# Page numbers read ahead of the wait for a buffer, on SP's and POOL's queues

## The chip, the cores and the metric

The kernel runs on one core of one Trainium2 chip. The metric is the device time of one execution in microseconds (us), as the median of several runs. The engines of the core are TensorE (PE; its weight loads are PEld), VectorE (DVE), ScalarE (ACT), GpSimd (POOL) and SyncE (SP). Each engine takes its instructions in the order in which they are written. SP and POOL here do little else than wait for semaphores and issue DMAs, so that each of them is in effect a queue of transfers; the transfers of both run on the core's 16 DMA engines. Rows that name SPq or POOLq show the instructions of these queues themselves: register loads, register arithmetic, issues.

## The reference, cut to what matters

One step of a decoder layer, for a prompt of 1024 tokens and for 8 samples with 4 new tokens each. Only the attention of the samples bears on the change. Each sample has 4096 past tokens, whose keys and values lie in pages of 128 tokens, and a page table says which:

```
k_past = cache_k[page_table].reshape(db, past_len, N_HEADS, HEAD_DIM)   # 8 samples x 32 pages
v_past = cache_v[page_table].reshape(db, past_len, N_HEADS, HEAD_DIM)
sp = einsum('bqhd,bkhd->bhqk', q, k_past) * scale + d_new[..., None] + rev[:, :, None, :]
p  = softmax(concatenate([sp, sn], -1), -1)
out = einsum('bhqk,bkhd->bqhd', p[..., :n_past], v_past) + (the new tokens' part)
```

A page of keys is 128 x 512 float32, 256 KB, and so is a page of values. There are 256 pages in use, so 64 MB of keys and 64 MB of values are read in all. Around this stand the input projection, the causal attention of the prompt, a short convolution, the merge, cross attention and a mixture of 32 experts.

## The kernel before, in words

The past of the samples is worked off in 64 units (`NSU`), 4 pages to a unit and 8 units to a sample. One loop of 74 slots on PE (line 1242 on, `for n in range(NSU + LAG)`) carries everything: slot n takes the scores of unit n (`sample_scores`, matmuls at L1206), turns the scores of unit n - 1 (`sort_scores`, L1215), does its share of the prompt's work (projections until about slot 28, the prompt's attention from slot 29 to slot 72) and at its end weighs the values of unit n - 10 (`weigh_pages`, L1226; `LAG` is 10). DVE runs a loop of the same slots; at the end of its slot n it turns the keys of unit n + 2 (`turn_keys`, L2098: two transposes from `kraw` to `kt`), after a wait for their landing. So DVE stands at that wait when keys are late, and the rest of its work for the next slot stands behind it.

**Keys, on SP's queue.** `load_unit(n)` (L883) reads the unit's 4 page numbers from the table in SBUF into registers (`unit_pages`, L822 to L824: per number a TENSOR_LOAD, a FUSED_REGOPS for the bounds and a SEQ_ASSERT), and then issues 4 DMAs of 256 KB into `kraw[n % 2]` (`load_keys`, L834 to L836). There are two buffers. Ahead of the call, from unit 2 on, SP waits for `kt_ready >= n - 1` (L911), that is until DVE has turned unit n - 2, which had the same buffer. Between the units SP issues other transfers (`rev`, columns of `w_in` called `early`, `negk`), with waits of their own.

**Values, on POOL's queue.** `load_values(n)` (L2919) waits until the unit's place is free, then reads the 4 page numbers in the same way and issues 4 DMAs into `vpage` (L2926). For units 2 to 53 there are two places, and the wait is for `v_used`, which PE's last matmul of `weigh_pages(n - 2)` raises. From unit 54 on (`MORE_VS`) the two key buffers, no longer wanted for keys, are places for values too: units 54 and 55 wait for `kt_ready`, and the later ones for `v_used` of four units back. Here too some stores stand between the units (`v_prompt` after unit 14, a tile of `k_prompt` after each of units 22 to 30).

After the loop SP loads `xnT` back (L948) once the last block of the prompt's attention is through (slot 72), and PE goes on with the convolution's projections (L1274).

Of the kernel before, what the change touches and what calls it, by code (L numbers as in the profile page):

```python
# [145 lines left out]
def build_program(nc, t):  # L146

    ctx = ExitStack()
    with ctx:
# [18 lines left out]
        def sem(name):  # L168
            return ctx.enter_context(nc.semaphore(name))
# [245 lines left out]
        kt_ready, st_ready = sem("kt_ready"), sem("st_ready")  # L415
# [406 lines left out]
        def unit_pages(eng, n):  # L822

            return [eng.value_load(pages[0:1, ds(n * 4 + p, 1)], min_val=0, max_val=N_POOL - 1) for p in range(4)]  # L824

        def value_place(n):

            return n % VS if n < MORE_VS else (n - MORE_VS + VS) % 4

        def values_in(n):  # L830

            return sum(value_place(m) == value_place(n) for m in range(n))

        def load_keys(eng, n, p, page):  # L834

            eng.dma_start(kraw[n % 2][:, p, :], t["cache_k"][ds(page, 1)].rearrange("a s d -> (a s) d")  # L836
                          ).then_inc(k_in[n % 2], 16)
# [18 lines left out]
        def _(sp):  # L856
# [8 lines left out]
            def early_load(slot, c0):  # L865

                sp.dma_start(early[slot], w3(t["w_in"], c0 + slot * 256, 256)).then_inc(early_in[slot], 16)
# [14 lines left out]

            def load_unit(n):  # L883

                for p, page in enumerate(unit_pages(sp, n)):
                    load_keys(sp, n, p, page)

            def load_rev(b):

                if b >= 2:  # L890
                    R.read(sp, "sp", (b - 2) * SU + SU - 1)
                sp.dma_start(rev[b % 2], rev_d.rearrange("g h x -> (g h) x")[:, b * SU * PAGE:(b + 1) * SU * PAGE]
                             .unsqueeze(1).to_broadcast([4 * H, DS, SU * PAGE])).then_inc(rev_in[b % 2], 16)

            def slot_after(k):

                return PROMPT0 + 2 * k * PROMPT_SLOTS // (2 * NU) + 4

            def load_negk(hp):

                for p in range(2):
                    if hp >= 2:
                        k = (hp - 1) * PT - 1
                        R.read(sp, "ps", k, len(chunks(k)) - 1, p)
                    sp.dma_start(negk[hp % 2][p], neg_d[2 * hp + p:2 * hp + p + 1, 0:SEQ].to_broadcast([P, SEQ])
                                 ).then_inc(negk_in[hp % 2][p], 16)

            load_unit(0), load_unit(1)
            sp.dma_start(xn_d, xnT).then_inc(xn_stored, 16)
            for n in range(2, NSU):  # L910
                sp.wait_ge(kt_ready, n - 1)  # L911
                load_unit(n)
                if n == 3:
                    sp.wait_ge(rev_stored, 16 * 8)
                    load_rev(0)
                if n % SU == 6 and n < (DB - 1) * SU:
                    load_rev(n // SU + 1)
                if n == 7:
                    R.made(sp, "q", 1, 1)
                    early_load(0, O_V)  # L920
                if n == 8:
                    sp.wait_ge(neg_stored, 16)
                    sp.dma_start(nd, neg_d[:, SEQ:NT].unsqueeze(1).to_broadcast([H, DS, NS])).then_inc(nd_in, 16)
                if n == 9:
                    R.made(sp, "q", 3, 1)
                    early_load(1, O_V)
                if n == 15:
                    R.made(sp, "v", 0, PT - 1)
                    early_load(0, O_K)
                if n == 24:  # L930
                    R.made(sp, "v", 1, PT - 1)
                    early_load(1, O_K)
                if n == 27:
                    R.made(sp, "k", 1, 1)
                    load_negk(0)
                if n == 35:
                    R.made(sp, "k", 3, 1)
                    sp.wait_ge(xn_stored, 16)
                    load_negk(1)
                if n == slot_after(PT):  # L940
                    load_negk(2)
                if n == slot_after(2 * PT):
                    load_negk(3)
# [84 lines left out]
            n = sp.value_load(nblk[0:1, 0:1], min_val=2, max_val=MAXX + 2)  # L1028
# [1872 lines left out]
        def _(pool):  # L2901
# [16 lines left out]
                                   after[:, half, :, g * 32:(g + 1) * 32]).then_inc(rev_stored, 16)  # L2918
            def load_values(n):  # L2919

                if values_in(n):
                    pool.wait_ge(v_used, max(m for m in range(n) if value_place(m) == value_place(n)) + 1)
                elif n >= VS:
                    pool.wait_ge(kt_ready, NSU - 1 + n - MORE_VS)
                for p, page in enumerate(unit_pages(pool, n)):
                    pool.dma_start(vpage[value_place(n)][:, p, :], t["cache_v"][ds(page, 1)].rearrange("a s d -> (a s) d")  # L2926
                                   ).then_inc(v_in[value_place(n)], 16)

            pool.wait_ge(rev_stored, 16 * 8)
            for n in range(VS):  # L2930
                load_values(n)
# [5 lines left out]
            for n in range(VS, NSU):  # L2937
                load_values(n)
                if n == 14:
                    R.read(pool, "v", 1, PT - 1)  # L2940
                    pool.dma_start(t["v_prompt"].rearrange("(i p) d -> p i d", p=P), vtok[:, 0:PT, :]).then_inc(v_stored, 16)
                    pool.dma_start(t["v_sample"], vtok[0:NS, PT, :]).then_inc(v_stored, 16)
                i = n - (KOUT0 - SU)
                if 0 <= i < TILES:
                    R.read(pool, "kout", i)
                    dst = t["k_prompt"][i * P:(i + 1) * P, :] if i < PT else t["k_sample"]
                    pool.dma_start(dst, kstage[i % 2][0:rows_of(i), :]).then_inc(stage_stored[i % 2], 16)
# [40 lines left out]
            n = pool.value_load(nblk[0:1, 0:1], min_val=2, max_val=MAXX + 2)  # L2988
# [103 lines left out]
```

## Time and profile before

| | |
|---|---|
| median of 3 runs | 2085.11 us (2084.84 to 2086.15) |
| the profiled execution's own time | 2084.26 us |
| its span | 2082.4 us |
| loop of the attention, as read here | about 60 to 585 us |
| DMA engines' busy share from 160 to 280 us, and from 280 to 525 us | 0.96 and 0.94 |
| PE busy in the same stretches | 112.72 of 120 us, and 202.54 of 245 us |

Times in rows count from the start of the span. The DMA share is the time that packets took, summed over the 16 engines and divided by 16 times the stretch; packets overlap a little, so it can pass 1. A row of waits tells who waited for whom, for how long in total, how often, and the longest. A row of the chain of waits is start, length and what; "issue" in it is time in which an engine waited for nothing that the profile shows. Matmuls' ends are modelled, so a busy PE is an upper bound.

### The profile page before, as it was taken

The numbers are of one execution on the slowest core, as the hardware profiler recorded it, in microseconds if no ns is written. First come the engines' busy times: TensorE is split into PE (matmuls) and PEld (weight loads), VectorE is DVE, ScalarE is ACT, GpSimd is POOL, SyncE is SP. The second block draws the span as 40 slices with busy tenths as digits, with TensorE's granted clock in tenths as the row PEclk, the third lists the DMA queues.
The fourth block names the chain that finished last, engine by engine and source line by source line (L and its number), as shares of the span: only waits on it lengthen the run. The fifth ranks groups of instructions, "written<-read, shape, count | busy, mean of one in ns | idle before, by whom it ended". The sixth has DMA issues, their size and how long they took to land.

```text
span 2082.4 us, 33477 instructions
## 1 busy us (share of the span) xinstructions
PE 1897.4 (91%) x12402; PEld 1123.6 (54%) x12402; DVE 832.2 (40%) x1867; ACT 443.0 (21%) x1021; POOL 262.7 (13%) x402
## 2 busy tenths in 40 slices
PE   6998987888879999999999989995999999999994
PEld 4676654455458868888884467643333333333331
DVE  5643456777555623333326324435111111111115
ACT  3111124433400101111111123231222222222223
POOL 0202323323400000000000000000111111111110
PEclk9999999999979999999999999997999999999997
DMA  7659999998741122102112204019899999999966
GB/s 270 230 180 325 343 328 329 349 331 312 256 170 51 51 93 70 51 11 61 51 36 78 71 33 152 21 59 340 280 383 384 376 373 377 375 375 370 368 242 255
DMA packets 207018, 458.55 MB, mean 220 GB/s; under 512 B 18625, under 2 KB 48338, under 8 KB 206730
## 3 DMA queue, kind: packets, MB, share of 16 engines
q1 hardware_dynamic: 174282, 357.89, 48.2%
q0 software_dynamic: 32576, 98.53, 13.7%
q8 instruction: 99, 1.62, 0.3%
q14 instruction: 61, 0.50, 0.1%
HBM read 432.44 MB, written 32.17 MB: 223 GB/s over the span
## 4 chain that ended last, share of the span: by engine, by line
PE 70%; DMA 10%; DVE 7%; issue 5%; ACT 3%; SPq 2%; POOLq 2%; DVEq 1%; POOL 0%; ACTq 0%
PE ps L1274 17%; PE ps L1570 11%; PE ps L1601 6%; PE ps L1325 5%; PE ps L1581 5%; PE ps L1354 5%; DMA kraw<-in_cache_k 3%; DMA vpage<-in_cache_v 3%; PE ps L1610 3%; PE ps L1075 3%; PE ps L1443 2%; DVE kt L2098 2%; PE ps L1103 2%; PE ps L1118 2%; POOLq L824 1%
## 5 line engine op out<-in xcount | busy, mean ns | idle before, releaser
L1570 PE MATMUL ps<-gu,xgT 128*64 128x512 f32 x1024 | 226.8, 595 | 0.9 <-ACT xgT L1915 0.9
L2098 DVE STREAM_TRANSPOSE kt<-kraw 128x1024 f32<-128x1024 f32 x128 | 151.2, 1220 | 78.7 <-DMA kraw<-in_cache_k 70.4
L2926 POOL DMA_DIRECT2D vpage<-in_cache_v x232 | 124.7, 537 | 307.5 <-issue 289.0
L1274 PE MATMUL ps<-xnT,ring 128*128 128x264 f32 x672 | 161.4, 391 | 0.9 <-issue 0.9
L2814 DVE TENSOR_TENSOR sig_a<-ps,sig_a 128x256 f32<-128x256 f32 x32 | 13.6, 425 | 324.1 <-ACT sig_a L1919 324.1
L1274 PEld LDWEIGHTS ps<-xnT,ring 128*128 128x128 f32 x672 | 129.1, 193 | 25.4 <-issue 3.1
L1570 PEld LDWEIGHTS ps<-gu,xgT 128*64 128x64 f32 x1024 | 70.5, 137 | 132.0 <-issue 128.9
L1601 PE MATMUL ps<-wd,hidT_a 128*64 128x512 f32 x512 | 116.9, 598 | 19.7 <-ACT hidT_a L1925 9.9
L1581 PE MATMUL ps<-gu,xgT 128*32 128x512 f32 x1024 | 115.8, 592 | 0.0
L1103 PE MATMUL ps<-xnT,early 128*128 128x352 f32 x320 | 101.9, 474 | 4.2 <-DVE xnT L2042 4.2
L1226 PE MATMUL ps<-vpage,sprobT 128*32 128x512 f32 x464 | 66.7, 645 | 21.8 <-DMA vpage<-in_cache_v 21.7
L1206 PEld LDWEIGHTS ps<-kt,qblk 128*32 128x32 f32 x2048 | 60.8, 116 | 41.4 <-issue 39.6
L1103 PEld LDWEIGHTS ps<-xnT,early 128*128 128x128 f32 x320 | 61.1, 195 | 38.4 <-issue 9.1
L2959 POOL DMA_DIRECT2D x_d<-xs x5 | 2.7, 541 | 613.5 <-DVE xs L731 613.5
L1601 PEld LDWEIGHTS ps<-wd,hidT_a 128*64 128x64 f32 x512 | 37.2, 136 | 77.1 <-issue 63.8
L1829 ACT ACTIVATE gate<-gate 128x264 f32<-128x264 f32 x64 | 27.1, 423 | 235.1 <-DVE gate L2447 235.1
L1581 PEld LDWEIGHTS ps<-gu,xgT 128*32 128x32 f32 x1024 | 33.1, 110 | 77.0 <-issue 77.0
L1206 PE MATMUL ps<-kt,qblk 128*32 128x128 f32 x2048 | 73.1, 286 | 0.3 <-DVE kt L2098 0.3
L1118 PE MATMUL ps<-early,xnT 128*128 128x256 f32 (+1 forms) x288 | 66.3, 385 | 1.1 <-DMA early<-in_w_in 1.1
L1707 ACT ACTIVATE probT<-ps 128x512 f32<-128x512 f32 (+3 forms) x96 | 43.6, 488 | 93.6 <-PE ps L1168 93.2
L1610 PE MATMUL ps<-wd,hidT_b 128*32 128x512 f32 x512 | 61.6, 598 | 1.3 <-ACT hidT_b L1934 1.3
L1325 PE MATMUL ps<-cyT,upw 128*128 128x264 f32 x256 | 62.2, 386 | 0.0
(441 smaller groups left out, 2963.2 us busy)
## 6 DMA issues: line engine op xcount, KB each, us to landing
kraw<-in_cache_k SPq DMA_DIRECT2D x256, 256.0 KB, 4.9
gu<-in_w_expert_gate SPq DMA_DIRECT2D x32, 2048.0 KB, 20.3
gu<-in_w_expert_up SPq DMA_DIRECT2D x32, 2048.0 KB, 24.9
wd<-in_w_expert_down SPq DMA_DIRECT2D x31, 2048.0 KB, 21.2
vpage<-in_cache_v POOLq DMA_DIRECT2D x232, 256.0 KB, 4.8
ring<-in_w_in SPq DMA_DIRECT2D x12, 1024.0 KB, 8.8
yy<-y_d SPq DMA_DIRECT2D x16, 512.0 KB, 10.5
early<-in_w_in SPq DMA_DIRECT2D x6, 1024.0 KB, 10.3
```

Source lines behind the costliest of these rows:

```text
L1103: last = nc.tensor.matmul(bank(R.bank(name, f, n))[:, 0:NC_], weight[:, k, :], xnT[:, k, cols_of(n)], start=k == 0, stop=k == KD - 1)
L1118: last = nc.tensor.matmul(bank(R.bank(kind, a, b))[0:r, 0:256], xnT[:, k, b * P:b * P + r], early[a][:, k, :], start=k == 0, stop=k == KD - 1)
L1206: last = nc.tensor.matmul(bank(5)[j * 32:(j + 1) * 32, 0:PAGE], qblk[b % 2][:, 2 * j + x % 2, first:first + 32], kt[n % 2][:, :, 4 * j + x ...
L1274: last = nc.tensor.matmul(bank(R.bank(name, f, q))[:, 0:QT], weight[:, k], src[:, k, cols], start=k == 0, stop=k == HK - 1)
L1325: last = nc.tensor.matmul(bank(R.bank(name, f, q, half))[:, 0:QT], upw[f % 2][:, x, k, :], src[:, k, quarter(half, q)], start=k == 0, stop ...
L1354: last = nc.tensor.matmul(bank(R.bank(name, i)), left[:, k], right[:, k], start=k == 0, stop=k == HK - 1)
L1570: last = nc.tensor.matmul(bank(0)[h * BA:(h + 1) * BA, :].rearrange("p (x n) -> p x n", x=2), src[:, k, 0:BA], weight[:, k, :, h * DE // 2 ...
L1581: last = nc.tensor.matmul(bank(1)[c:c + BB, :].rearrange("p (x n) -> p x n", x=2), src[:, k + odd, BA:BLK], weight[:, k + odd, :, h * DE / ...
L1601: last = nc.tensor.matmul(bank(6)[o * BA:(o + 1) * BA, :], hidT_a[:, c % 2, c // 2 * BA:(c // 2 + 1) * BA], weight[:, c, o * 512:(o + 1) * ...
L1610: last = nc.tensor.matmul(bank(7)[q:q + BB, :], hidT_b[:, odd, c // 2 * BB:(c // 2 + 1) * BB], weight[:, c + odd, o * 512:(o + 1) * 512], ...
L2098: last = nc.vector.transpose(kt[n % 2].rearrange("p c e s -> p (c e s)")[:, x * 1024:(x + 1) * 1024], kraw[n % 2].rearrange("p c d -> p (c ...
L2926: pool.dma_start(vpage[value_place(n)][:, p, :], t["cache_v"][ds(page, 1)].rearrange("a s d -> (a s) d")).then_inc(v_in[value_place(n)], 16)
```

## The change

In both functions the reading of the 4 page numbers is moved ahead of the wait. On SP the wait moves from the loop into `load_unit`, behind the reads and ahead of the first DMA; the condition and the count stay (`kt_ready >= n - 1` for n of 2 and more). On POOL `unit_pages` is called ahead of the two forms of the wait. No instruction is added or left out, and the order of the DMAs on each queue is the same; the order against the other waits of each queue is the same too.

```
             def load_unit(n):
 
-                for p, page in enumerate(unit_pages(sp, n)):
+                numbers = unit_pages(sp, n)
+                if n >= 2:
+                    sp.wait_ge(kt_ready, n - 1)
+                for p, page in enumerate(numbers):
                     load_keys(sp, n, p, page)
...
             for n in range(2, NSU):
-                sp.wait_ge(kt_ready, n - 1)
                 load_unit(n)
...
             def load_values(n):
 
+                numbers = unit_pages(pool, n)
                 if values_in(n):
                     pool.wait_ge(v_used, max(m for m in range(n) if value_place(m) == value_place(n)) + 1)
                 elif n >= VS:
                     pool.wait_ge(kt_ready, NSU - 1 + n - MORE_VS)
-                for p, page in enumerate(unit_pages(pool, n)):
+                for p, page in enumerate(numbers):
                     pool.dma_start(vpage[value_place(n)][:, p, :], ...
```

## Rows read from the trace of the kernel before

**Rows 1.** Busy times, clock and DMA in six stretches; columns in the first line.

```profile
core 0: us, PE busy (x) PEld busy (x) DVE busy (x) ACT busy (x) POOL busy (x), PEclk, DMA share, GB/s
60.00:160.00 100.00, 98.52 (x871) 70.04 (x873) 48.76 (x92) 18.70 (x42) 6.34 (x11) 1.00 0.58 188
160.00:280.00 120.00, 112.72 (x1092) 73.48 (x1084) 53.46 (x100) 14.76 (x46) 37.98 (x70) 0.97 0.96 341
280.00:525.00 245.00, 202.54 (x2705) 124.73 (x2708) 177.45 (x505) 95.99 (x249) 78.57 (x147) 0.94 0.94 326
525.00:585.00 60.00, 43.55 (x418) 22.83 (x410) 23.25 (x94) 20.97 (x52) 22.91 (x43) 0.90 0.81 274
240.00:260.00 20.00, 20.00 (x190) 12.09 (x189) 9.34 (x24) 3.81 (x12) 6.59 (x13) 1.00 1.04 387
1500.00:1900.00 400.00, 388.53 (x2448) 133.22 (x2443) 69.06 (x136) 86.20 (x180) 64.78 (x67) 1.00 1.03 376
```

**Rows 2.** Line 824, the reads of page numbers: ns min/median/max, on SP and POOL.

```profile
L824 SPq TENSOR_LOAD <-pages x256: 260/266/720, 38.7 to 513.3; - x128
L824 SPq FUSED_REGOPS  x256: 147/150/187, 39.2 to 513.6; - x128
L824 POOLq TENSOR_LOAD <-pages x256: 282/285/1000, 68.9 to 572.0; - x128
```

**Rows 3.** Chain of waits at SP: first read, first issue, flight of a unit's keys.

```profile
239.49 2.38 DVE kt L2098 x2
241.88 0.28 SPq L824
...
244.10 0.04 SPq L836
...
245.88 10.84 DMA kraw<-in_cache_k
```

**Rows 4.** Chain of waits at POOL: weighing, first read, first issue, flight of values.

```profile
416.34 1.11 PE ps L1226 x8
417.47 0.29 POOLq L824
...
419.65 0.04 POOLq L2926
...
422.31 6.62 DMA vpage<-in_cache_v
```

**Rows 5.** Waits of SP's and of POOL's queue from 160 to 525 us.

```profile
SPq L824 <- DVE kt L2098: 121.6, 44, 7.4
POOL vpage L2926 <- issue: 263.7, 56, 36.4
POOL vpage L2926 <- PE ps L1226: 10.2, 2, 5.4
```

**Rows 6.** PE's waits: 160 to 280 us (first row), 280 to 525, and 525 on (last).

```profile
PE ps L1226 <- DMA vpage<-in_cache_v: 7.3, 6, 2.7
...
PE ps L1226 <- DMA vpage<-in_cache_v: 14.0, 8, 2.9
PE ps L1185 <- DVE diag L2196: 8.7, 5, 2.7
PE ps L1154 <- DVE ftop L2180: 6.8, 6, 4.1
...
PE ps L1226 <- DMA kraw<-in_cache_v: 13.6, 3, 7.9
```

**Rows 7.** DVE's waits for keys, 160 to 280 us and 280 to 525 us.

```profile
DVE kt L2098 <- DMA kraw<-in_cache_k: 40.3, 12, 5.7
...
DVE kt L2098 <- DMA kraw<-in_cache_k: 25.7, 14, 3.3
```

**Rows 8.** POOL in order of time, units 52 to 55 and 63 of the values.

```profile
517.44 2.29 POOL L2926 DMA_DIRECT2D vpage<-in_cache_v  x4 [2.25 <-issue]
524.23 2.29 POOL L2926 DMA_DIRECT2D vpage<-in_cache_v  x4 [4.50 <-issue]
528.79 1.13 POOL L2926 DMA_DIRECT2D kraw<-in_cache_v  x2 [2.27 <-issue]
...
533.63 2.29 POOL L2926 DMA_DIRECT2D kraw<-in_cache_v  x4 [2.26 <-issue]
...
573.11 2.29 POOL L2926 DMA_DIRECT2D kraw<-in_cache_v  x4 [2.25 <-issue]
```

**Rows 9.** Chain of waits at the end of attention.

```profile
530.83 7.27 DMA kraw<-in_cache_v
573.29 18.67 DMA xnT<-xn_d
```

More of the change, by code:

```diff
@@ L883, in load_unit @@
             def load_unit(n):
-                for p, page in enumerate(unit_pages(sp, n)):
+                numbers = unit_pages(sp, n)
+                if n >= 2:
+                    sp.wait_ge(kt_ready, n - 1)
+                for p, page in enumerate(numbers):
                     load_keys(sp, n, p, page)
@@ L910, in _ @@
             for n in range(2, NSU):
-                sp.wait_ge(kt_ready, n - 1)
                 load_unit(n)
@@ L2919, in load_values @@
             def load_values(n):
+                numbers = unit_pages(pool, n)
                 if values_in(n):
@@ L2924, in load_values @@
                     pool.wait_ge(kt_ready, NSU - 1 + n - MORE_VS)
-                for p, page in enumerate(unit_pages(pool, n)):
+                for p, page in enumerate(numbers):
                     pool.dma_start(vpage[value_place(n)][:, p, :], t["cache_v"][ds(page, 1)].rearrange("a s d -> (a s) d")
```

## The prediction

> **What bounds the kernel now.** I read the busy times by stretch first. The attention loop has four parts that differ. From 60 to 160 us PE is busy for 98.5 of 100 us with the projections of the prompt and the DMA engines are at a share of 0.58: PE is the bound. From 160 to 280 us PE is still busy for 112.7 of 120 us, and the DMA engines are at 0.96. From 280 to 525 us PE falls to 202.5 of 245 us, with DMA at 0.94 and DVE at 177.5. From 525 us on only values are still to come, at 0.81 [rows 1]. A saturated set of DMA engines shows 1.03 to 1.04 here: the expert stage, and the 20 us from 240 on [rows 1]. So in the middle of the loop the transfers are near their limit but not at it, and PE has 42 us of idle time in 245.
>
> Then the chain of waits, for what stands between one transfer and the next. For keys: DVE ends a unit's transposes at 241.87, SP starts reading at 241.88, its first issue begins at 244.10, and the last of the four pages flies for 10.84 us from 245.88 [rows 3]. For values: PE ends its weighing at 417.45, POOL reads from 417.47, comes to its first issue at 419.65, and the last page flies 6.62 us from 422.31 [rows 4]. The reader is to see that the 2.2 us of reading stand in a loop on both queues: place free, read, issue, land, use, place free.
>
> Last the waits of the engines. PE stood 7.3 us (6 times) and 14.0 us (8 times) for values in the two middle stretches, and 13.6 us (3 times) at the end [rows 6]; DVE stood 40.3 and 25.7 us for keys [rows 7].
>
> **The change part by part.** *What is moved.* Per unit and queue 4 x (TENSOR_LOAD, FUSED_REGOPS, SEQ_ASSERT): 4 x (0.266 + 0.150 us and small gaps) on SP, 4 x (0.285 + about the same) on POOL [rows 2]. From the chain it is 244.10 - 241.88 = 2.22 us on SP and 419.65 - 417.47 = 2.18 us on POOL [rows 3, 4]; I take 2.2 for both. Nothing is added, so nothing new stands behind the wait; the 4 issues remain there as before. The first two units of each queue have no wait and don't change.
>
> *Whether there is a wait to hide it in.* SP waited 121.6 us at 44 of its 49 units from 160 to 525 us, 2.8 us each [rows 5]. On POOL a unit without any wait shows a gap of 2.25 us before its first DMA (the reading, less what the queue runs ahead) [rows 8]. Its gaps from 160 to 525 us are 263.7 + 10.2 = 273.9; without the first long one of 36.4 they are 237.5, and 51 units at 2.25 would be 114.8. So 122.7 us are waiting, 2.4 us a unit [rows 5, 8]. Most units of both queues can thus hide most of the 2.2 us. A unit whose place is free already gains nothing, since the queue must read anyway.
>
> The Trainium skill, "DMA: Bandwidth & Descriptors", Latency and other measured facts, gives a tensor_load a floor of about 600 ns. The rows show 266 and 285 ns; by the page the hidden time of a unit would be nearer 4 x 0.75 = 3.0 us, an estimate, and by the rows it is 2.2.
>
> *60 to 160 us.* PE is the bound with 1.5 us of idle time [rows 1]. Gain: 0, with bounds 0 and 1.5.
>
> *160 to 280 us.* PE's idle time is 7.3 us, all of it waits for values [rows 1, 6]. But the DMA engines are at 0.96, and for 20 us of it at 1.04; values asked for earlier then queue for the same engines. I take 0; bounds 0 and 7.3.
>
> *280 to 525 us.* PE's 14.0 us of waiting for values come to 1.75 us a time, none above 2.9 [rows 6], so that values 2.2 us earlier would end nearly all of it. Two things give back. The DMA share is 0.94: at 1.00 the same transfers would take 245 x 0.06 = 14.7 us less, at 1.03 245 x (1 - 0.94/1.03) = 21.4 us less [rows 1], so that the gain is capped not far above. And where values come in time, PE finds the next late thing: it waits 8.7 and 6.8 us for DVE's sums and maxima here [rows 6], and DVE itself stands 25.7 us for keys [rows 7]. Keys come earlier too, but on the same DMA engines. I take half of the 14.0, 7.0 us; bounds 0 and 21.4. The granted clock is 0.94 of 2.4 GHz on the mean of this stretch [rows 1]; I leave it as it is.
>
> *525 us on.* From unit 54 the values' places are free long before POOL comes to them: the gaps are 2.25 to 2.27 us, reading alone [rows 8], and the change can't touch these. They follow one another, though, and the chain goes through unit 54's flight (7.27 us from 530.83) to the reload of xnT at 573.29 [rows 9]. The last unit before them, 53, has a gap of 4.50 us: 4.50 - 2.25 = 2.25 us of waiting, enough to hide its 2.2 us of reading. So unit 54 and all behind it start 2.2 us earlier, beside what the loop has won before. PE stands for kraw's values at this end [rows 6] and can take it. Gain 2.2; bounds 0 (if PE is late for another cause) and 2.2.
>
> Sum: 0 + 0 + 7.0 + 2.2 = 9.2 us. What follows the attention keeps its length. The profiled execution took 2084.26 (span 2082.4 and 1.9 around it); 2084.26 - 9.2 = 2075.1. The median of the runs is 0.85 above this execution, so I forecast 2075.9.
>
> **The rivals.** *The DMA engines absorb it* (same, 0.20). Requests go out 2.2 us earlier and land as late as before, because the engines at 0.94 to 0.96 are in effect full. For it: the keys' flight of 10.84 us at the saturated place, against 6.62 us for values elsewhere [rows 3, 4]. Against it: 1.03 is seen in this very kernel [rows 1]. Only the 2.2 us at the end remain, where the share is 0.81: 2085.1 - 2.2 = 2082.9. The Trainium skill, "DMA: Bandwidth & Descriptors", Issuing engines are not separate DMA queues, states the rule behind this: all issuing engines share the same 16 DMA engines, and a second issuer saves only the time of issuing. The rows agree that both queues share one limit (their sum is what reaches 1.04), not that the limit has been reached throughout.
>
> *Keys push values back* (slower, 0.10). SP's requests move as far as POOL's, and keys are used by DVE two slots ahead, values by PE at once. If a whole unit of keys, 1.05 MB, now goes in ahead of a unit of values, it costs these 1.05 MB / 341 GB/s = 3.1 us [rows 1], against 2.2 us won: 0.9 us later at each of PE's 14 waits in the middle [rows 6], 12.6 us in all, 2097.7. It decides from the point where the flight of values grows by more than 2.2 us. For it: DVE's long waits for keys [rows 7] show that keys are the hungrier stream. Against it: POOL's requests move ahead too, and two buffers keep keys from running away.
>
> *The loop opens up* (faster still, 0.13). Keys in time free DVE, DVE's results free PE, and the loop runs to the DMA engines' limit: 120 x (1 - 0.96/1.03) = 8.2 and 21.4 us from the shares [rows 1], of which PE's idle time admits 7.3 and 21.4, with 2.2 at the end: 30.9 us, 2054.2. For it: PE's 42 us of idle time; against it: DVE's 177.5 busy us of 245 in a chain with PE and ACT. More likely a part of this.
>
> *The change does not do what it says* (same, 0.03): the queues come so late that reads remain exposed, as at the last ten units. The waits of 2.8 and 2.4 us a unit speak against it. 2085.1.
>
> **How the numbers follow.** The forecast's own case has 0.54, from about 2069 (all of the 14.0 and the 2.2) to 2081. What a measurement of this kernel can tell from no change is 0.2%, 4.2 us. Faster: 0.54 + 0.13 = 0.67. Same: 0.20 + 0.03 = 0.23. Slower: 0.10. The range leaves out most of the slow rival and the far half of the loop that opens up: 2063 (23 us less, all of PE's waits for values gone: 7.3 + 14.0, and 2.2) to 2086.5.
>
> **What would show it.** Right: on SPq and POOLq the reads stand ahead of the wait, and from DVE's last transpose to SP's first issue, and from PE's weighing to POOL's, it is about 0.1 us instead of 2.2; PE's waits for values from 280 to 525 us fall from 14.0 us to about 7; the DMA share there rises to 0.96 to 0.98; the reload of xnT starts about 9 us earlier. The last ten units of values keep gaps of 2.25 us. Wrong: flights that grow by 2 us while the loop keeps its pace (absorbed); PE's waits for values above 21 us in the middle (pushed back); DVE's waits for keys nearly gone and xnT more than 16 us earlier (opened up).

## The result, and the profile after

The changed kernel takes 2058.26 us (median of 6 runs, 2056.42 to 2062.89), the one before in the same session 2084.98 (6 runs, 2077.34 to 2089.22). The ratio is 0.9878, 95% interval 0.9858 to 0.9899: 25 us faster. Two later sessions gave 0.9879 and 0.9865. The forecast was 2075.9 with a range from 2063.0; the direction was right, the size was not. The profiled execution took 2061.25 us, 23.0 less than the one of before.

First the stretches (columns as in [rows 1]). The middle one now ends at 505 us, since the loop is through some 20 us earlier:

```profile
60.00:160.00 100.00, 100.00 (x908) 71.31 (x910) 48.63 (x93) 18.92 (x42) 6.35 (x11) 1.00 0.63 204
160.00:280.00 120.00, 117.58 (x1167) 75.13 (x1159) 57.81 (x110) 16.57 (x52) 40.10 (x74) 0.97 1.01 367
280.00:505.00 225.00, 194.73 (x2584) 120.34 (x2583) 171.52 (x491) 91.99 (x239) 76.81 (x144) 0.94 0.94 337
505.00:565.00 60.00, 45.95 (x433) 24.12 (x430) 25.01 (x99) 22.64 (x55) 22.42 (x42) 0.90 0.82 275
```

From 160 to 280 us PE is busy for 117.6 us instead of 112.7, and the DMA engines move 367 GB/s instead of 341 [rows 1]. From 280 us on they move 337 GB/s (to 505) instead of 326 (to 525) at the same share of 0.94. The granted clock of each stretch is the same in both traces (1.00, 0.97, 0.94 and 0.90), so that in the main it isn't the clock that sets them 23 us apart.

Next the chain of waits (what released what, followed back from the end) of the changed kernel around 240 us, where the chain of before ran from one transfer of keys to the next [rows 3]:

```profile
225.26 0.99 PE ps L1228 x8
...
232.28 1.00 PE ps L1228 x8
...
239.30 1.04 PE ps L1228 x8
240.34 0.02 issue
240.36 0.04 POOLq L2929
...
242.78 12.64 DMA vpage<-in_cache_v
```

It runs on PE alone from weighing to weighing (L1228, the L1226 of before), 7.02 us apart, and only at 240.34 goes over to a transfer. There POOL's first instruction behind the weighing comes 0.02 us after it; before, 2.2 us of reading lay there [rows 4]. The 7.02 us are no gain of their own: the kernel before has its weighings there 7.02 us apart too (units 10 to 14, from 226.75 us on).

The waits of both queues from 160 to 505 us, then PE's for values and DVE's for keys, each from 160 to 280 and from 280 to 525 us:

```profile
SPq L836 <- DVE kt L2100: 107.5, 41, 8.7
...
POOL vpage L2929 <- PE ps L1228: 223.3, 42, 34.2
...
PE ps L1228 <- DMA vpage<-in_cache_v: 2.1, 1, 2.1
...
PE ps L1228 <- DMA vpage<-in_cache_v: 3.1, 4, 1.2
...
DVE kt L2100 <- DMA kraw<-in_cache_k: 28.8, 10, 7.9
...
DVE kt L2100 <- DMA kraw<-in_cache_k: 7.8, 6, 3.9
```

SP now waits at L836, the issue, and no longer at L824, the read [rows 5]: the change does what it says. PE's waits for values are 5.2 us instead of 21.3 [rows 6], DVE's for keys 36.6 instead of 66.0 [rows 7].

POOL in order of time tells where the time was won. Before, at the first values that wait for a place (unit 2) and at the store behind unit 14:

```profile
163.72 2.32 POOL L2926 DMA_DIRECT2D vpage<-in_cache_v  x4 [36.41 <-issue]
...
247.02 0.92 POOL L2941 DMA_DIRECT2D out_v_prompt<-vtok  x1
```

The same two in the changed kernel, and then units 52, 53, 54 and 63, the counterparts of [rows 8]:

```profile
160.05 2.32 POOL L2929 DMA_DIRECT2D vpage<-in_cache_v  x4 [34.19 <-PE ps L1228]
...
236.25 0.92 POOL L2944 DMA_DIRECT2D out_v_prompt<-vtok  x1
...
498.02 2.29 POOL L2929 DMA_DIRECT2D vpage<-in_cache_v  x4 [2.26 <-issue]
503.71 2.29 POOL L2929 DMA_DIRECT2D vpage<-in_cache_v  x4 [3.40 <-PE ps L1228]
508.26 1.12 POOL L2929 DMA_DIRECT2D kraw<-in_cache_v  x2 [2.25 <-issue]
...
552.67 2.29 POOL L2929 DMA_DIRECT2D kraw<-in_cache_v  x4 [2.26 <-issue]
```

Unit 2 is asked for 3.7 us earlier: 2.2 us are its own hidden reading, 1.5 lie ahead of it. The store stands 10.8 us earlier: 7.1 more. Unit 54 stands 508.26 against 528.79, 20.5 us earlier: 9.7 more. The last ten units keep their gaps of 2.25 us. The reload of xnT starts 20.0 us earlier, against [rows 9]:

```profile
553.25 17.97 DMA xnT<-xn_d
```

The other 2.8 us of the 22.8 between the spans lie behind that point: 0.7 in this transfer, and 1.0 in one group of 8 matmuls behind it, which ran in a stretch at half the clock (granted 0.50, 1.2 GHz, from 597 to 603 us) before and at the full clock after,

```profile
601.15 2.98 PE L1274 MATMUL ps<-diff,conv_sum 128*128 128x264 f32 x8
```

```profile
580.29 1.94 PE L1276 MATMUL ps<-diff,conv_sum 128*128 128x264 f32 x8
```

so that this part is not the hidden reading itself. About 1 us lies in the rest of the kernel and was not traced.

The weighings tell more closely where the loop got ahead. Those of units 5 and 7 before, with what PE waited for, and in the changed kernel:

```profile
191.36 1.06 PE L1226 MATMUL ps<-vpage,sprobT 128*32 128x512 f32 x8 [0.59 <-DMA vpage<-in_cache_v]
...
205.57 1.07 PE L1226 MATMUL ps<-vpage,sprobT 128*32 128x512 f32 x8 [2.66 <-DMA vpage<-in_cache_v]
```

```profile
186.60 1.06 PE L1228 MATMUL ps<-vpage,sprobT 128*32 128x512 f32 x8
...
198.57 1.07 PE L1228 MATMUL ps<-vpage,sprobT 128*32 128x512 f32 x8
```

Both units use the same place. Before, the circle from the one to the other took 14.2 us and PE waited at its end; after, PE does the two slots in 12.0 us and waits for nothing. From the end of unit 0's weighing to the end of unit 8's it is 54.3 us before and 47.2 after (46.6 and 47.3 in the two later traces of the change; 52.3 and 54.3 in e10 and e4 below, which have the old order there). From unit 8 to unit 14 it is 40.8 us in both: there PE is busy all the time, and nothing is won.

### The profile page after: what moved, and what is told of

The parts are those of the page before. It is cut to its first block, busy times and chain, and to the rows that moved or that the text cites. A ratio compares the mean times of both kernels' runs of the same rounds, so it can differ in the third digit from the quotient of the medians.

```text
span 2059.6 us, 33477 instructions
## 1 busy us (share of the span) xinstructions
PE 1900.0 (92%) x12402; PEld 1123.7 (55%) x12402; DVE 831.9 (40%) x1867; ACT 442.7 (21%) x1021; POOL 262.5 (13%) x402
## 4 chain that ended last, share of the span: by engine, by line
PE 79%; DVE 6%; DMA 5%; issue 4%; ACT 3%; DVEq 1%; POOLq 1%; SPq 1%; POOL 0%; ACTq 0%
PE ps L1276 17%; PE ps L1572 11%; PE ps L1603 6%; PE ps L1327 6%; PE ps L1583 5%; PE ps L1105 5%; PE ps L1356 5%; PE ps L1120 3%; PE ps L1612 3%; PE ps L1077 3%; PE ps L1445 2%; PE ps L1208 2%; PE ps L1228 2%; DMA vpage<-in_cache_v 2%; DMA kraw<-in_cache_k 1%
## 5 line engine op out<-in xcount | busy, mean ns | idle before, releaser
L2100 DVE STREAM_TRANSPOSE kt<-kraw 128x1024 f32<-128x1024 f32 x128 | 151.1, 1219 | 45.3 <-DMA kraw<-in_cache_k 36.6
L1228 PE MATMUL ps<-vpage,sprobT 128*32 128x512 f32 x464 | 64.4, 625 | 5.6 <-DMA vpage<-in_cache_v 5.5
L1327 PE MATMUL ps<-oT,upw 128*128 128x264 f32 x256 | 62.2, 386 | 0.0
```

The lines of the kernel that those rows point to most:

```text
L1228: last = nc.tensor.matmul(bank(6)[j * QH:(j + 1) * QH, :], sprobT[:, u, j * QH:(j + 1) * QH], vpage[value_place(n)][:, j, :], start=u == 0 ...
L1327: last = nc.tensor.matmul(bank(R.bank(name, f, q, half))[:, 0:QT], upw[f % 2][:, x, k, :], src[:, k, quarter(half, q)], start=k == 0, stop ...
L2100: last = nc.vector.transpose(kt[n % 2].rearrange("p c e s -> p (c e s)")[:, x * 1024:(x + 1) * 1024], kraw[n % 2].rearrange("p c d -> p (c ...
```

## The experiments

Eleven runs followed, in three sessions, each beside runs of the kernel before; e8 and e11 are the change once more, and e9 is e6 once more. Times are medians; ratios are to the kernel before on the same chip, with 95% intervals. Differences in us are worked out from the ratios.

**Keys alone, values alone.** e1 has the edit of `load_unit` and its caller only, e2 that of `load_values` only.

```
e1:   SP: numbers = unit_pages(sp, n); wait; issue       POOL: as before
e2:   SP: as before                                      POOL: numbers = unit_pages(pool, n); wait; issue
```

> Only SP's reads stand ahead of the wait; POOL's stay behind it. Theory V (the loop of the values sets the pace: weighing, read, issue, flight, weighing two slots on, against two slots of PE's own work): keys earlier by 2.2 us are of little use, since DVE turns them two slots ahead; 2 to 6 us faster than before, and PE's waits for values from 160 to 525 us stay near 21 us. Theory K (the keys set the pace through DVE, which stood 66 us for them): 14 us faster or more. Theory D (both streams share the DMA engines, any earlier request fills them): about 12 us, half of the change's 26.

> Only POOL's reads stand ahead of the wait; SP's stay behind it. Theory V: 16 to 22 us faster than before, most of the change's 26; PE's waits for values fall from 21 to about 5 us. Theory K: 8 us or less. Theory D: about 12 us.

e1: 2079.68 us, 0.9966 (0.9950 to 0.9981), 7 us faster. e2: 2082.01 us, 0.9970 (0.9956 to 0.9984), 6 us faster. None of the three theories stands. V wanted 16 us or more of the values alone, K 14 or more of the keys alone, and D 12 of each. The two together are worth 25 us, nearly twice the sum of the two alone. The waits of the traced runs show a part of why. PE's for values and DVE's for keys, each from 160 to 280 and from 280 to 525 us, first with the keys alone ahead:

```profile
PE ps L1228 <- DMA vpage<-in_cache_v: 8.9, 5, 3.5
...
PE ps L1228 <- DMA vpage<-in_cache_v: 23.6, 17, 3.0
...
DVE kt L2100 <- DMA kraw<-in_cache_k: 21.9, 7, 5.3
...
DVE kt L2100 <- DMA kraw<-in_cache_k: 7.7, 4, 4.1
```

and then with the values alone ahead:

```profile
PE ps L1226 <- DMA vpage<-in_cache_v: 0.2, 1, 0.2
...
PE ps L1226 <- DMA vpage<-in_cache_v: 4.0, 3, 2.0
...
DVE kt L2098 <- DMA kraw<-in_cache_k: 56.5, 14, 10.9
...
DVE kt L2098 <- DMA kraw<-in_cache_k: 29.3, 16, 6.3
```

With the keys ahead DVE's waits fall from 66.0 to 29.6 us, but PE's rise from 21.3 to 32.5. With the values ahead PE's fall to 4.2, but DVE's rise to 85.8. The wait that is taken from one stream turns up in the other. One thing is to be kept in mind: these are single traced runs. That of e1 took 2088.22 us, the slowest of its 11 and slower than the trace of before, and the granted clock from 280 to 505 us was 0.92 in e1 and e2 against 0.94 before. In e1 a page of values also takes longer from issue to landing, 5.5 us in the median from 280 to 525 us against 4.6 before, so that a part of PE's longer waits lies in the transfers themselves.

This gives theory M, formed here: each stream is a loop of its own (place free, read, issue, land, use), the slots take as long as the longer of the two loops and PE's own work, and before the change both loops were longer than PE's work by about as much. The weighings bear it out in part. From unit 14's to unit 48's took 246.3 us before (250.2 in e10's trace), 254.4 with the keys alone, 253.9 with the values alone, and 237.4 with both (239.0 and 234.2 in the later traces): there neither alone won anything, as M has it. But from unit 0's to unit 8's the keys alone took 51.2 and the values alone 49.9 of the 54.3 us, against 47.2 for both: there the two gains add up, as far as one can tell (traces of the old order differ by 2 us here). For the values the circle of 14.2 us against two slots of 12.0 is shown above; the keys' circle was not set against the slots, and that it was "as much" longer is not shown.

**One part of the time alone.** e3 reads ahead only for keys up to unit 29 and values up to unit 18, e4 only for the rest.

```
e3:   numbers = unit_pages(sp, n) if n <= 29 else None      (pool: n <= 18)
e4:   numbers = unit_pages(sp, n) if n > 29 else None       (pool: n > 18)
      ...wait...
      for p, page in enumerate(numbers or unit_pages(sp, n)):
```

> Both reads ahead of the wait, but only for keys up to unit 29 and values up to unit 18, those fetched before about 280 us. The prediction gave this part 0 because the DMA engines are at 0.96 there. If that was the step that failed: 9 to 13 us faster than before, kept to the end. If what is won there is lost again later (the second part waits for something that did not move): 0 to 4 us.

> The complement: keys from unit 30 on and values from unit 19 on. The prediction gave this part 7.0 and the end 2.2. Between the traces of the change and of before, the weighing of unit 19 stood 11.8 us and that of unit 61 20.0 us earlier, so 8 to 10 us faster than before if the parts add up; 15 or more if the second part alone could win most of it.

e3: 2075.81 us, 0.9949 (0.9930 to 0.9968), 11 us faster, kept to the end. e4: 2066.05 us, 0.9907 (0.9881 to 0.9934), 19 us faster, more than the 8 to 10 expected. So the first part was wrongly given nothing, and the second part alone was worth twice the forecast's 9.2. Together they are 30 against 25, no more apart than the intervals allow. A part of e4's 19 us can be the clock's: from 280 to 505 us it was granted 0.97 in its trace, against 0.94 in those of before and of the change.

**More and less reading behind the wait.** e5 is the kernel before with the numbers read twice behind the wait; e7 is the change with only two of four numbers ahead.

```
e5:   +  if n >= 2:                      unit_pages(sp, n)       # thrown away
      +  if VS <= n < MORE_VS - 1:       unit_pages(pool, n)     # thrown away
e7:      numbers = unit_pages(sp, n, range(2))
         ...wait...
      +  numbers += unit_pages(sp, n, range(2, 4))               (pool alike)
```

> The kernel before, with each unit's four numbers read twice behind the wait (keys of units 2 to 63, values of units 2 to 52; the first four are thrown away): 2.2 us more between a free place and the first issue, on both queues, nothing else. Theory M (each stream is a loop of its own, free, read, issue, land, use, and the slots take the time of the longer of the two loops, so that neither alone is worth much and both together are): 20 to 35 us slower, since both loops grow. The prediction's theory (the DMA engines are at 0.94 to 0.96 and half of what moves the requests is lost in their queue): 8 to 14 us slower. If the DMA engines alone were the bound: under 4 us.

> Two of the four numbers ahead of the wait and two behind it, on both queues: 1.1 us of each unit hidden instead of 2.2. Theory M, with loops that shorten together: 10 to 17 us faster than before, about half of the change's 26. If there is a threshold (the loops drop below the pace of PE's slots after the first 1.1 us): 20 us or more. If the last part is what counts: under 7 us.

> The changed kernel once more, on the same chip as the three others, as their base: 22 to 30 us faster than before by the first measurement.

e5: 2122.75 us, 1.0193 (1.0163 to 1.0222), 40 us slower. e7: 2066.13 us, 0.9906 (0.9878 to 0.9934), 20 us faster. e8, the change: 2061.58 us, 0.9879 (0.9854 to 0.9904), 25 us faster. From 4.4 us behind each wait down to 2.2, 1.1 and 0, the steps are 40, 20 and 6 us. Per us of reading that is 18, 18 and 5. Reading behind the wait costs time, the more the longer it is. Above 1.1 us every us counts alike in these medians; the last 1.1 us seems to bring less (6 us, but the intervals of e7 and e8 overlap), as M has it where PE's own work comes near the loops. M had 20 to 35 for e5 and 10 to 17 for e7; both came out above, so that M's sizes were wrong and only its sign stands. The prediction's theory (8 to 14 us for e5) falls, and so do the DMA engines as the bound (under 4). The waits of e5, in the same order and stretches, and its DMA:

```profile
PE ps L1228 <- DMA vpage<-in_cache_v: 15.2, 8, 3.1
...
PE ps L1228 <- DMA vpage<-in_cache_v: 37.0, 17, 4.7
...
DVE kt L2100 <- DMA kraw<-in_cache_k: 63.7, 14, 10.4
...
DVE kt L2100 <- DMA kraw<-in_cache_k: 39.4, 18, 4.9
...
160.00:280.00 120.00, 104.70 (x1029) 69.05 (x1031) 49.54 (x95) 14.45 (x44) 33.66 (x62) 0.99 0.92 318
280.00:525.00 245.00, 191.63 (x2364) 118.07 (x2358) 156.18 (x439) 81.64 (x210) 71.37 (x133) 0.91 0.86 299
```

Both waits rise, PE's to 52.2 us and DVE's to 103.1, and the DMA engines fall to 318 and 299 GB/s. The median flight of a page of values from 160 to 280 us falls too, from 5.7 to 4.4 us. The transfers follow the loops here; they do not lead them.

**The end of attention.** e6 takes two of the ten last units from POOL's queue, on top of the change; e9 is the same kernel in another session, beside e11, the change again; e10 has this edit alone on the kernel before.

```
SP, behind the last keys:
+  for n in (MORE_VS, MORE_VS + 1):
+      numbers = unit_pages(sp, n)
+      sp.wait_ge(kt_ready, NSU - 1 + n - MORE_VS)
+      for p, page in enumerate(numbers):
+          sp.dma_start(vpage[value_place(n)][:, p, :], ...).then_inc(k_in[n % 2], 16)
POOL:  load_values(n) for the other units;  PE: weigh_pages waits for k_in at these two
```

> The change, and the values of units 54 and 55 issued by SP, which has no keys left to fetch; POOL's row of ten units without a wait becomes one of eight. If the end waits for POOL's row: about 2 us faster than the change (PE stood 1.7 us for unit 54 and 2.1 for unit 62 in its trace, the latter beside the reload of xnT). If the end is PE's own work from slot 65 on: 0 to 2 us, hardly to be told. More than 4 us would speak for a longer row of waits than the trace shows.

> The same kernel as e6, once more. It was 8.4 us faster than the change, but its trace stood 6.6 us ahead at unit 52 already, where both kernels have run the same instructions. If that is a matter of the run: 2 to 4 us faster than the change, what the end gives by the two traces (1.5 us from unit 52 to 61, 1.6 in the reload of xnT). If it belongs to the program: 7 to 10 us again.

> The edit of e6 on the kernel before: values of units 54 and 55 on SP, all reads behind their waits. The end alone: 3 to 6 us faster than before (PE stood 3.2 us for unit 54). If the edit moves the middle of the loop too, as e6 seemed to show: 8 us or more.

> The changed kernel on the same chip as the two others, as their base: 22 to 28 us faster than before, as twice measured.

e6: 2053.15 us, 0.9839 (0.9813 to 0.9865), 8.4 us below e8 of its session. e9: 2057.34 us, 0.9848 (0.9821 to 0.9875), 1.3 us below e11 (2058.67 us, 0.9865, 0.9837 to 0.9892). So the 8.4 us did not come again. The lead in the middle of the loop belonged to the run: at the values of unit 52, where e6's trace stood 6.6 us ahead of e8's, that of e9, the same program, stands 2.3 us behind e11's (497.95 against 495.62). e10: 2080.71 us, 0.9971 (0.9948 to 0.9994), 6 us faster than before; its interval (1 to 11 us) does not tell the 3 to 6 of the end from more. PE's waits at the end, from 505 to 580 us, first in e11 and then in e9:

```profile
PE ps L1228 <- DMA kraw<-in_cache_v: 8.4, 3, 6.7
```

```profile
PE ps L1238 <- DMA kraw<-in_cache_v: 4.2, 2, 4.0
```

One of the three waits, that of 0.6 us at unit 54, is gone, and the longest, at the last unit, falls from 6.7 to 4.0 us; but that one lies beside the reload of xnT. The best version that ran is this one (e6, e9): ahead of the change in both sessions, but by 1 to 8 us, an amount that these runs do not settle.

## Why the prediction was wrong

**What stood.** The reads did move ahead of the waits, 2.2 us a unit, with waits to hide them in. The last ten units kept their gaps, and unit 53 hid its reading: the end gave its 2.2 us. PE's waits for values fell from 280 us on, from 14.0 to 3.1 us (7 were forecast), and xnT starts earlier (20.0 us; 9 were forecast, and more than 16 was named as the sign that the loop opens up). The share of the DMA engines from 280 us on did not rise to the 0.96 to 0.98 that were forecast; it stayed at 0.94.

**The step that failed: "160 to 280 us ... values asked for earlier then queue for the same engines. I take 0; bounds 0 and 7.3."** Between unit 2 and the store behind unit 14 the trace won 7.1 us, nearly all of the upper bound, and e3 with its 11 us shows the gain without the rest of the change. The share of 0.96 was read as nearly full, but it is a mean over stretches with different limits. The first two of them before:

```profile
160.00:215.00 55.00, 49.30 (x529) 34.37 (x524) 25.88 (x48) 7.06 (x23) 17.22 (x32) 0.97 0.93 324
215.00:256.00 41.00, 41.00 (x400) 25.83 (x394) 15.39 (x34) 4.97 (x15) 14.32 (x26) 1.00 0.98 355
```

and up to the same weighing of unit 8 in the changed kernel:

```profile
160.00:206.00 46.00, 45.71 (x490) 32.16 (x486) 23.47 (x46) 6.97 (x22) 17.20 (x32) 1.00 0.99 354
```

PE's waits for values lay in the first of them (5.7 of the 7.3 us), where the engines moved 324 GB/s; after the change they move 354 there. In the second, at 0.98, PE was busy throughout, and there was nothing to win. (The granted clock of the first is 0.97 before and 1.00 after; worked out from these, up to 55 x 0.03 = 1.7 of the 7.1 us can be the clock's, an estimate.) Nor did what was asked for earlier land as late as before: a page of values takes 5.9 us in the median from issue to landing from 160 to 280 us in the changed kernel,

```profile
vpage<-in_cache_v POOLq DMA_DIRECT2D x72, 256.0 KB, 5.9
```

against 5.7 before,

```profile
vpage<-in_cache_v POOLq DMA_DIRECT2D x68, 256.0 KB, 5.7
```

so 0.2 of the 2.2 us was lost in the queue (0.3 from 280 to 525 us: 4.9 against 4.6), and not all of it.

**280 to 525 us: half of the 14.0.** From the store on to unit 54's request the trace won 9.7 us where 7.0 was forecast (in the two traces this also takes in the stretch from about 247 to 280 us). The halving rested on the same cap, "at 1.00 the same transfers would take 14.7 us less": the share stayed at 0.94 while the bytes per us rose by 3%. The second thing that was to give back, that PE then finds the next late result of DVE or ACT, was not seen either: all these waits of PE come to 28.3 us from 280 to 525 us before and to 28.1 after, the two that were named to 8.7 and 6.8 before [rows 6], and after to

```profile
PE ps L1187 <- DVE diag L2198: 9.4, 8, 2.8
...
PE ps L1156 <- DVE ftop L2182: 2.2, 5, 0.8
```

e4, 19 us alone, shows that the halving was too careful.

**60 to 160 us: 0.** In the pair of traces it gave 1.5, its upper bound. But e10 and e4, which have the old order there, ask for unit 2 by 1.1 and 1.6 us earlier than the trace of before (162.66 and 162.16 against 163.72), so that it isn't shown to be the change's.

**Sum.** 1.5 + 7.1 + 9.7 + 2.2 (the hidden reading of the last unit itself) = 20.5 us at unit 54's request, for the 9.2 forecast. The lower end of the range doesn't follow from its terms either: 7.3 + 14.0 + 2.2 = 23.5 us leave 2061.6, not 2063; the 2058.26 measured lies below both.

**The rivals.** "The loop opens up" came nearest: its 2054.2 is 4 us off, and it had 0.13. Its argument, that keys in time free DVE, is half of the truth: e2 shows that without the keys the values bring 6 us, and e1 that without the values the keys bring 7. Nor did the loop run to the DMA engines' limit, as it had it: their share stayed at 0.94 from 280 us on. "The DMA engines absorb it" is refuted by the result and by the flights, which grew by 0.2 and 0.3 us and not by 2.2. "Keys push values back" names a real effect, but not its sign in sum: in e1, with only the keys ahead, the flight of values from 280 to 525 us is 0.9 us longer, short of the 2.2 us from which this rival was to decide, and PE's waits for values rise by 11 us, but the median of its runs is still 7 us faster than before. The chances added what belongs together: the forecast priced the values' waits alone and the keys' only as a thing that gives back.

**What stays open.** Why runs of one program differ by up to 21 us here (2073.99 to 2095.18 for the kernel before, in 17 runs of one session), so that one trace can stand 6.6 us ahead of another of the same code. The record shows that the slower runs have, on the whole, the lower mean granted clock (0.960 at 2095.18 us; 0.967, 0.970 and 0.970 at the three fastest, 2073.99, 2076.73 and 2079.43). The runs of the change have 0.964 to 0.972. Whether the clock is the cause or follows from PE's waits was not tested, nor how much of the medians' 25 us it adds; in the traced pair it is 0.965 before and 0.964 after, at 23.0 us. Open is also why the two streams' gains add in the first part of the loop and not in the second.

## What to carry to other kernels

Where two streams feed a loop, write out each one's own circle (place free, read, issue, land, use) and set it against the time of the slots that it has; take the time out of both circles in one edit, because out of one alone most of it can go into the other's wait. A DMA share of 0.96 over a long stretch is no reason to price an earlier request at nothing: cut the stretch where the waits end, read the share where the engine in question waits, and compare the bytes per us with the most that the same kernel reaches. Reading addresses into registers belongs ahead of the wait for the buffer, wherever the queue would only have stood there.

## What the runs showed of the hardware

The busy share of the DMA engines does not follow the bytes exactly: 326 GB/s (280 to 525 us before) and 337 GB/s (280 to 505 us after) were moved at the same 0.94, and 367 at 1.01. The time of a 256 KB page of values from issue to landing is no constant: from 160 to 280 us its median was 4.4 us at 318 GB/s (e5), 5.7 at 341 (before) and 5.9 at 367 (after), but from 280 to 525 us it was 4.6 at 326 GB/s (before) and 5.5 at 319 (e1), so that the GB/s alone don't tell it. And a read of a page number, 0.27 us in the median, took up to 1.09 us on SP in the changed kernel (0.72 before), now ahead of the wait, where it costs nothing as long as the queue would have waited anyway:

```profile
L824 SPq TENSOR_LOAD <-pages x256: 260/267/1093, 39.2 to 492.4; - x128
```
